# Two products per contraction step instead of three in the first mixer's feature-major projections

## The diff under test

The three products of a contraction step become two. `w_hi` meets the whole of `h_both` in one matmul of 512 columns, so that the left half of the bank gets `w_hi h_hi` and the right half `w_hi h_lo`; `w_lo h_hi` is added to the left half. To join the halves, ScalarE copies the right half of every unit to the place of the result, and VectorE adds the left half to it. Queries are then ready; keys and convolution inputs get their scaling in a second VectorE instruction, on the result in place. ScalarE's copy of a convolution input waits until the convolution two units before has left that buffer.

```diff
--- before.py
+++ after.py
@@ -348,6 +348,7 @@
         q_stored = sem("q_stored")
         k_stored = sem("k_stored")
         mqk_scaled = sem("mqk_scaled")
+        rest_copied = sem("rest_copied")
         mqk_base = sem("mqk_base")
         gl_taken = sem("gl_taken")
         merged_in = sem("merged_in")
@@ -478,8 +479,13 @@
         YM_TURN = (60, 64, 66, 69)
         MERGE_TURN = (78, 82)
 
-        def out_bank(i):
-            return bank[i % 3 if i < U_MO else (i + 1) % 3][:, 0:T]
+        def out_bank(i, rest=False):
+            return bank[i % 3][:, T:2 * T] if rest else bank[i % 3][:, 0:T]
+
+        def projected(i):
+            if i >= U_MQK:
+                return mqs[:, (i - U_MQK) % 2]
+            return aqk[:, (i - U_QK) // 2 + HEADS * (i % 2)]
 
         V_FM, V_C1, V_OUT = 4, 14, 18
         FM_UNITS = 10
@@ -863,9 +869,11 @@
                         act.wait_ge(g_tok_ready, l + 1)
                         nc.scalar.activation(e_tok[:], tok[:, 2 * HEADS:].rearrange("p (a h) -> p a h", a=QT), ACT.Exp,
                                              scale=-1.0).then_inc(e_ready, 1)
-                    if i < U_MQK and i % 2 == 0:
+                    if i < U_MO:
                         act.wait_ge(unit_done, u0 + i + 1)
-                        nc.scalar.activation(aqk[:, (i - U_QK) // 2], out_bank(i), ACT.Copy).then_inc(q_stored, 1)
+                        if i > U_MQK + 1:
+                            act.wait_ge(conv_done, l * 8 + i - U_MQK - 1)
+                        nc.scalar.activation(projected(i), out_bank(i, True), ACT.Copy).then_inc(rest_copied, 1)
                     if U_MQK < i <= U_MQK + 8:
                         conv_base(i - 1 - U_MQK)
                     for c in MO_CHUNKS:
@@ -1567,17 +1575,17 @@
                     lo_next()
                     if i in (22, 30):
                         o_scale((i - 22) // 8)
-                    if i < U_MQK and i % 2:
-                        dve.wait_ge(unit_done, u0 + i + 1)
-                        nc.vector.tensor_tensor(aqk[:, HEADS + (i - U_QK) // 2], out_bank(i), rs_all[:, 0:T],
-                                                ALU.mult).then_inc(k_stored, 1)
-                    if U_MQK <= i < U_MO:
-                        m = i - U_MQK
-                        dve.wait_ge(unit_done, u0 + i + 1)
-                        if m > 1:
-                            dve.wait_ge(conv_done, l * 8 + m - 1)
-                        nc.vector.tensor_tensor(mqs[:, m % 2], out_bank(i), rs_all[:, 0:T],
-                                                ALU.mult).then_inc(mqk_scaled, 1)
+                    if i < U_MO:
+                        dst = projected(i)
+                        dve.wait_ge(rest_copied, l * 24 + i - U_QK + 1)
+                        r = nc.vector.tensor_tensor(dst, out_bank(i), dst, ALU.add)
+                        if i < U_MQK and i % 2 == 0:
+                            r.then_inc(q_stored, 1)
+                        else:
+                            r.then_inc(dve_step, 1)
+                            dve.wait_ge(dve_step, stepped())
+                            nc.vector.tensor_tensor(dst, dst, rs_all[:, 0:T], ALU.mult).then_inc(
+                                k_stored if i < U_MQK else mqk_scaled, 1)
                     if U_MQK < i <= U_MQK + 8:
                         conv(i - 1 - U_MQK)
                     if U_GL <= i < U_GL + 16 and i % 2 == 0:
@@ -2371,7 +2379,12 @@
                             chunk(c, j, t)
                         continue
                     waits(i)
-                    model_unit(out_bank(i), u, h_hi, h_lo)
+                    for k in range(KT):
+                        w = slice(k * P, (k + 1) * P)
+                        nc.tensor.matmul(bank[i % 3][:], w_hi[:, u % RING, w], h_both[:, k], start=(k == 0), stop=False)
+                        r = nc.tensor.matmul(out_bank(i), w_lo[:, u % RING, w], h_hi[:, k], start=False,
+                                             stop=(k == KT - 1))
+                    r.then_inc(unit_done, 1)
 
                 def merged(u):
                     k = u - u0 - U_OUT
```

## The computation

```python
h = rmsnorm(x, mix_norm_pre[l])
z = h @ w_in[l]
aq, ak, av, mq, mk, mv, mo, mi, mf, gl = jnp.split(z, SPLIT_IDX, axis=-1)
ya = diff_attention(aq, ak, av, lam, lam_init, attn_norm_w[l])
mqk = jax.nn.silu(causal_depthwise_conv(jnp.concatenate([mq, mk], axis=-1), conv_w[l], conv_b[l]))
```

## The kernel as it stood

| | |
|---|---|
| time, median of 3 runs | 1893.89 us (1893.48 to 1894.36) |
| time of the profiled execution | 1894.01 us |
| its span in the profile | 1892.2 us |
| TensorE busy | 1880.0 us (99%) |
| VectorE busy | 1306.6 us (69%) |
| ScalarE busy | 1113.3 us (59%) |
| chain that ended last | PE 95%, DVE 3%, DMA 1% |
| granted TensorE clock | 0.999 |

### One profiled run, no edit

How to read it: one execution, slowest core, us unless ns; L and a number is a source line. 1 busy time by engine, 2 the same in 40 slices (tenths; PEclk the granted TensorE clock), 3 DMA queues, 4 the chain that set the end, 5 groups by cost and what they waited for, 6 DMA issues and landing times.

```text
span 1892.2 us, 26306 instructions
## 1 busy us (share of the span) xinstructions
PE 1880.0 (99%) x9962; PEld 1591.6 (84%) x9962; DVE 1306.6 (69%) x2214; ACT 1113.3 (59%) x1744; POOL 12.0 (1%) x26
## 2 busy tenths in 40 slices
PE   9999999999999999999999999999999999999998
PEld 7888899888888888888988888888888888988887
DVE  6555878585755575558775767555868888768887
ACT  6444766554644564457665656445757666757664
POOL 0000000000000000000000000000000000000000
PEclk9999999999999999999999999999999999999999
DMA  8555545545555555555455556655545555545553
GB/s 299 190 188 177 178 135 186 181 160 185 205 190 185 182 182 189 188 178 171 152 174 172 168 166 210 201 188 165 173 132 190 191 190 185 201 134 189 191 189 101
DMA packets 94413, 341.10 MB, mean 180 GB/s; under 512 B 10592, under 2 KB 11920, under 8 KB 93904
## 3 DMA queue, kind: packets, MB, share of 16 engines
q1 hardware_dynamic: 92560, 330.82, 52.8%
q0 software_dynamic: 1584, 8.52, 1.2%
q10 hardware_dynamic: 144, 0.09, 0.0%
HBM read 338.04 MB, written 1.08 MB: 179 GB/s over the span
## 4 chain that ended last, share of the span: by engine, by line
PE 95%; DVE 3%; DMA 1%; ACT 0%; issue 0%; DVEq 0%; ACTq 0%
PE stream L2011 13%; PE stream L2013 13%; PE stream L2012 13%; PE acc L2011 8%; PE acc L2013 8%; PE acc L2012 8%; PE stream L2491 8%; PE stream L2492 4%; PE stream L2005 4%; PE stream L2006 3%; PE stream L2007 3%; PE stream L2100 1%; DVE w_lo L1166 1%; PE acc L2214 1%; DMA w_raw<-in_w_down 1%; DVE x_residual L1207 1%
## 5 line engine op out<-in xcount | busy, mean ns | idle before, releaser
L1166 DVE TENSOR_TENSOR w_lo<-w_raw,w_hi 128x1024 fp32r<-128x1024 f32 x623 | 758.4, 1223 | 379.5 <-ACT w_hi L621 377.4
L621 ACT ACTIVATE w_hi<-w_raw 128x1024 fp32r<-128x1024 f32 x623 | 655.1, 1055 | 391.2 <-PE stream L2013 277.3
L2011 PE MATMUL stream<-w_hi,h_both 128*128 128x512 f32 x1024 | 403.8, 394 | 0.1
L2013 PE MATMUL stream<-w_lo,h_both 128*128 128x512 f32 x1024 | 399.2, 390 | 0.0
L2012 PE MATMUL stream<-w_hi,h_both 128*128 128x512 f32 x1024 | 398.6, 389 | 0.0
L2011 PEld LDWEIGHTS stream<-w_hi,h_both 128*128 128x128 f32 x1024 | 192.3, 188 | 40.8 <-DVE h_both L1645 0.8
L2013 PEld LDWEIGHTS stream<-w_lo,h_both 128*128 128x128 f32 x1024 | 192.2, 188 | 40.9
L2012 PEld LDWEIGHTS stream<-w_hi,h_both 128*128 128x128 f32 x1024 | 192.4, 188 | 38.7
L2491 PE MATMUL stream<-h_both,w_hi 128*128 128x512 f32 x608 | 216.1, 398 | 0.0
L2011 PE MATMUL acc<-w_hi,act_hi 128*128 128x512 f32 x528 | 211.0, 400 | 1.6 <-DVE act_lo L1259 1.5
L2013 PE MATMUL acc<-w_lo,act_hi 128*128 128x512 f32 x528 | 206.3, 391 | 0.0
(11 more groups left out here) (334 smaller groups left out, 2367.3 us busy)
## 6 DMA issues: line engine op xcount, KB each, us to landing
w_raw<-in_w_up SPq DMA_DIRECT2D x264, 512.0 KB, 3.3
w_raw<-in_w_mix SPq DMA_DIRECT2D x228, 512.0 KB, 3.4
w_raw<-in_w_down SPq DMA_DIRECT2D x132, 512.0 KB, 3.3
params<-in_params POOLq DMA_DIRECT2D x4, 859.5 KB, 5.5
neg_m_wide<-neg_m_rows POOLq DMA_DIRECT2D x2, 1024.0 KB, 6.3
x_residual<-in_x SPq DMA_DIRECT2D x4, 256.0 KB, 5.7
constants<-in_params POOLq DMA_DIRECT2D x2, 512.0 KB, 7.5
o_row_scales_wide<-row_scale_rows SPq DMA_DIRECT2D x4, 256.0 KB, 4.0
```

The source lines that it names most:

```text
L621: nc.scalar.activation(w_hi[:, u % RING], w_raw[:, u % RAW], ACT.Copy).then_inc(hi_ready, 1)
L1166: nc.vector.tensor_tensor(w_lo[:, u % RING], w_raw[:, u % RAW], w_hi[:, u % RING].bitcast(F32), ALU.subtract).then_inc(split_done, 1)
L2011: nc.tensor.matmul(dst, hi, w_hi[:, s, w], start=first, stop=False)
L2013: return nc.tensor.matmul(dst, hi, w_lo[:, s, w], start=False, stop=last)
```

## Forecast, written ahead of the run

TensorE was taken to bound the kernel; 2.6 us gained on its cadence against 2.8 us of waits in the convolution units came to about nil, so 1894.8 us was predicted, range 1891.2 to 1899.5.

## Measured

New time over old: 1.0105, so slower.

The changed kernel took 1913.76 us (median, 1912.86 to 1914.61) against 1894.09 us beside it: ratio 1.0105, 95% interval 1.0093 to 1.0118. It is 19.7 us slower. The profiled execution has a span of 1912.7 us.

A forecast was written before the change was run, and what follows sets the result against it.

The forecast's parts named there:

- VectorE has room in the query and key units: Query and key units: VectorE gets about 0.4 us more per unit and has room for it there.
- can add a little: Attention units: waits where the copy now stands behind the exponentials can add a little to a sum of about nil.
- The strongest way to slower: VectorE starts convolution units already late; TensorE waits over 4 us a layer, giving about 1900 us; slower overall had chance 0.32.
- The gain of the product: Projection units on TensorE: one weight load saved per contraction step, about 0.007 us, 384 times, 2.6 us gained.
- a neighbouring use of the same pair of matmuls: Second block's gate-and-value units: ten pairs of 512 plus 256 columns take 3.54 us, 0.354 us each, against 0.36 us.
- the durations of the rows, which suggest 70 us: TensorE matmul rows last longer than their share of time, so starts are counted, giving 2.6 us, not 70 us.
- The convolution units: the delay: VectorE's seventh-unit eviction ends about 310.4 us instead of 307.9; TensorE waits about 1.4 us a layer, 2.8 us in all.

## Looking back

### Why the prediction was wrong

The forecast was 1894.8 us (1891.2 to 1899.5), about no change; measured were 1913.76 us against 1894.09 us.

**Main cause.** The change put a ScalarE copy between the key projection and its use, and on ScalarE that copy stands behind the exponentials of the head before. This closes a ring of waits: scores of head h on TensorE, row maxima on VectorE, exponentials on ScalarE, copy of the key of head h+1 on ScalarE, add and multiply on VectorE, scores of head h+1. Before, VectorE evicted the key by itself, at 248.12 us, while ScalarE was still at the exponentials. Now VectorE has to wait for ScalarE (12.6 us in the first layer, in seven waits for the copy) and ScalarE for VectorE (14.8 us, in seven waits for row maxima), and each wait makes the other engine's next work late. The ring is about as long as the time that TensorE has for a head: two heads in the middle of the layer wait for nothing, three others for 0.26 to 0.60 us; when VectorE has one-time work in the ring as well, TensorE, which bounds the kernel, stands still. In the first layer it stood 0.60, 0.26, 2.05, 0.40 and 2.71 us before scores. The wait of 2.05 us follows the scan of the gates on VectorE, the one of 2.71 us follows the attention statistics; that these two set the moment is read from the order of the rows, no run takes them away. With the key units alone put back to three products the kernel took 1897.51 us, so 16.3 of the 19.7 us hang on them; with the keys still in two products but joined by VectorE alone it took 1898.09 us. The second shows that it is the passage through ScalarE, not the new product and not VectorE's work, of which that kernel had more. ScalarE's load alone is not it either: with the same 16 copies left on it, but ahead of the exponentials, 8.7 us came back.

**The clock took part, for less than it seems.** In the profiled execution the granted clock, as a share of 2.4 GHz, was 0.50 for 3.4 us behind the wait of 2.05 us, and for 6.8 us around and behind the one of 2.71 us; the second layer had 0.89, 0.94 and 0.83 over three windows of 10 us. Counted at half speed, that is 1.7 + 3.4 us in the first layer and 1.1 + 0.6 + 1.7 us in the second, 8.5 us. With the waits, 7.0 us in each layer, and 2.7 us gained, 14.0 + 8.5 - 2.7 = 19.8 us, which is what the units of the two layers grew by. But this is the account of one execution, and its terms replace each other. Of the four executions of the changed kernel one had a mean clock of 0.999 and still took 1912.86 us; the two at 0.995 took 1914.48 and 1914.61 us. So 18.8 of the 19.7 us are there with hardly any low clock, as far as one execution can show it, and the low clock added less than 2 us. A trace shows how: with the convolution units back in three products, the first layer took 26.6 us from the scores at 288.96 us to the end of its units with the clock at 1.00, and the second layer took 27.3 us for the same work (953.45 to 980.76) with 3.3 us of it at 0.50. That cost 0.7 us and not 1.7, because a wait of 0.7 us for VectorE, which the first layer has there, is gone in the second. The Trainium skill, page "TensorE: Matmul & The Clock Gate", section "What's actually happening", has two levels, 1.2 and 2.4 GHz, set by how busy the engine has been lately; the two levels, 0.50 and 1.00 here, agree.

**The step that failed.** The prediction said that VectorE has room in the query and key units, and that the copy behind the exponentials "can add a little". It asked how much work each engine had and not what each piece of work had to wait for. VectorE did have room there (8.35 of 10 us busy at 229 to 239 in the changed kernel, while TensorE waited), but the room went into standing still for the copy. The dependence was seen and given next to no price; the runs showed 12.0 us of waits before the scores in its place, and 16.3 us that went when the key units were put back. The strongest way to slower was put down to VectorE coming late into the convolution units; with those units put back to three products the kernel still took 1910.71 us. The Trainium skill, page "PSUM — Partial Sum Buffer", section "Engine vs sequencer instructions", calls the queues of ScalarE and VectorE "strict FIFO"; the trace agrees, the key's copy starting at 252.96 us, right behind the last instruction of the exponentials, although TensorE had finished its unit by 248.99 us, where the next transposes start.

**The gain of the product: right.** Expected were 0.007 us a contraction step and 2.6 us in all, from a neighbouring use of the same pair of matmuls; the whole units give 0.007 us a step and 2.7 us. That the durations of the rows, which suggest 70 us, must not be used was right.

**The convolution units: the delay right, the wait in another place.** The forecast had VectorE's eviction of the seventh unit end at about 310.4 us and TensorE wait 1.4 us for that bank. With the key units put back, that eviction ends at 310.5 us. But TensorE has by then waited 1.6 us at the transposes of the attention output, for VectorE's `ya_lo`, comes to the bank that much later, and finds it all but free: its weight load waits 0.4 us and its products show no wait there. That the two sizes are so near is partly luck. VectorE needed 3.4 us for a unit where it had needed 2.9 to 3.2. These waits, 3.2 us in the two layers, are more than the gain of 2.7 us, so that no kernel tried here beats the one before: the best took 1897.51 us against 1894.22 us. The queries alone in two products were not tried.

**Order on ScalarE alone.** With the key's copy ahead of the exponentials the kernel took 1905.1 us, with no instruction more or less. That frees the key, but ScalarE then waits for the unit, 2.63 us once, with the exponentials still to do, and TensorE waits 6.8 us in all for the turned probabilities. On an engine that runs in order, neither place is free: with the copy on VectorE, which had evicted the key before, the kernel took 1898.09 us.

### What to carry to other kernels

When a change moves or adds an instruction on an engine that works in order, write down what stands ahead of it there and what that waits for; if the chain comes back to where it began, its length has to fit into the period of the bounding engine with the one-time work of every engine in it, whatever the engines' busy shares are. Here 384 savings of 0.007 us each, 2.7 us, were used up by less than two waits of 2 us. The distance of starts, not the duration of rows, gives the worth of a matmul, and it is taken over whole units: four steps of 0.348 us would have promised 4.6 us. A cost that is summed from one trace (a wait here, a stretch of low clock there) overstates that cost when the terms can replace each other; executions that differ in that one term show what it is worth.

### What the runs showed of the hardware

The clock's fall is not a matter of the length of one wait alone. In the profiled execution of the changed kernel the granted clock fell to 0.50 behind a wait of 2.05 us; with the key's copy ahead of the exponentials, a wait of 2.09 us at 277.10 left it at 1.00, and with the convolution units in three products it stayed at 1.00 behind a wait of 2.62 us in the first layer, where it had been 0.50 behind 2.71 us in the changed kernel. The same kernel differs from one execution to the next as well. The mean clock was 0.995, 0.996, 0.999 and 0.995 in four executions of the changed kernel; 0.997, 1.000, 0.996 and 0.996 with the convolution units put back, for 1909.35, 1907.46, 1912.08 and 1912.22 us; and 0.999, 0.997, 0.997 and 0.998 with the copy ahead of the exponentials, for 1903.01, 1905.79, 1905.34 and 1904.85 us. So executions of one kernel with the lower clock were slower by up to 4.8 us. With the key units put back or joined by VectorE alone it was 0.999 or 1.0 in all executions.

The pair of matmuls, 512 and then 256 columns, repeats every 0.350 us in the median both in the second block's gate-and-value units (568 repeats) and in the units changed here (324 repeats at full clock), a quarter of the repeats take 0.349 us or less, another quarter 0.361 us or more. Short stretches of 0.348 and 0.354 us each are no difference between the two places.
